# Two product widths, a weight ring, two copies and a sum of squares changed in a two-layer transformer kernel

**Profile.** One profiled execution on the slowest core, in us unless ns is written; L12 is line 12 of the kernel. 1 busy time (PEld: TensorE's weight loads), 2 busy tenths in 40 slices (PEclk: granted clock), 3 DMA queues, 4 the chain that ended last, 5 costly groups with the idle time before them and its releaser, 6 DMA issues.

```text
span 1272.7 us, 21012 instructions
## 1 busy us (share of the span) xinstructions
PE 1203.4 (95%) x8565; PEld 1109.3 (87%) x8565; DVE 791.8 (62%) x1253; ACT 622.7 (49%) x980; POOL 135.0 (11%) x175
## 2 busy tenths in 40 slices
PE   2999998999989999999999889999999988999998
PEld 2999998988788999887789679999989976999997
DVE  6887998766586453555558755555554645655554
ACT  2457623455456454555355664444454655444442
POOL 0200000055030000021105010000000433000000
PEclk9899999999999999999999999999999989999999
DMA  9996779802557466332442435555645324555552
GB/s 323 297 318 197 231 249 308 273 1 87 183 169 242 138 203 192 100 100 100 141 132 76 165 117 185 195 176 189 198 135 164 115 86 133 166 193 174 196 176 90
DMA packets 164960, 219.93 MB, mean 173 GB/s; under 512 B 5884, under 2 KB 135840, under 8 KB 164864
## 3 DMA queue, kind: packets, MB, share of 16 engines
q1 hardware_dynamic: 163840, 216.69, 52.6%
q0 software_dynamic: 1024, 1.90, 0.5%
HBM read 217.53 MB, written 1.05 MB: 172 GB/s over the span
## 4 chain that ended last, share of the span: by engine, by line
PE 72%; DVE 13%; DMA 7%; ACT 5%; issue 2%; SPq 0%; ACTq 0%; DVEq 0%
PE ps L684 11%; PE ps L688 11%; PE ps L685 11%; PE ps L749 6%; PE ps L750 5%; PE ps L754 5%; DMA raw_weights<-in_a_w_in 5%; DVE w_lo L1715 4%; PE ps L727 3%; PE ps L723 3%; PE ps L722 3%; DVE acc L1797 2%; ACT w_hi L1346 2%; PE ps L893 1%; PE ps L992 1%
## 5 line engine op out<-in xcount | busy, mean ns | idle before, releaser
L1715 DVE TENSOR_TENSOR w_lo<-raw_weights,w_hi 128x1024 fp32r<-128x1024 f32 x348 | 428.1, 1241 | 270.7 <-ACT w_hi L1346 269.2
L1346 ACT ACTIVATE w_hi<-raw_weights 128x1024 fp32r<-128x1024 f32 x348 | 362.7, 1056 | 373.8 <-PE ps L688 96.9
L684 PE MATMUL ps<-act_hi,w_hi 128*128 128x256 f32 x1632 | 407.5, 287 | 4.2 <-ACT w_hi L1346 4.0
L685 PE MATMUL ps<-act_lo,w_hi 128*128 128x256 f32 x1632 | 399.9, 283 | 0.0
L684 PEld LDWEIGHTS ps<-act_hi,w_hi 128*128 128x128 f32 x1632 | 312.3, 191 | 11.8 <-issue 8.8
L685 PEld LDWEIGHTS ps<-act_lo,w_hi 128*128 128x128 f32 x1632 | 312.6, 192 | 3.3 <-issue 2.6
L688 PE MATMUL ps<-act_hi,w_lo 128*128 128x256 f32 x1632 | 229.3, 283 | 0.7 <-DVE w_lo L1715 0.6
L688 PEld LDWEIGHTS ps<-act_hi,w_lo 128*128 128x128 f32 x1632 | 210.4, 192 | 1.4 <-DVE w_lo L1715 1.4
L749 PE MATMUL ps<-w_hi,act_hi 128*128 128x512 f32 x328 | 130.9, 399 | 4.7 <-issue 3.3
L750 PE MATMUL ps<-w_hi,act_lo 128*128 128x512 f32 x328 | 129.1, 394 | 0.0
L754 PE MATMUL ps<-w_lo,act_hi 128*128 128x512 f32 x328 | 89.7, 392 | 0.1
(11 more groups left out here) (262 smaller groups left out, 1392.0 us busy)
## 6 DMA issues: line engine op xcount, KB each, us to landing
raw_weights<-in_ffn_w SPq DMA_DIRECT2D x66, 1024.0 KB, 5.1
raw_weights<-in_a_w_in SPq DMA_DIRECT2D x32, 1024.0 KB, 6.2
raw_weights<-in_mod_w SPq DMA_DIRECT2D x24, 1024.0 KB, 5.8
raw_weights<-in_kv_w SPq DMA_DIRECT2D x16, 1024.0 KB, 5.8
raw_weights<-in_b_w_in SPq DMA_DIRECT2D x16, 1024.0 KB, 5.5
raw_weights<-in_od_w_qkv SPq DMA_DIRECT2D x12, 1024.0 KB, 5.2
raw_weights<-in_kv_mod_w SPq DMA_DIRECT2D x8, 1024.0 KB, 5.5
raw_weights<-in_a_w_out SPq DMA_DIRECT2D x8, 1024.0 KB, 4.9
```

Of the source, the lines that this page charges most:

```text
L684: pe.matmul(dst, wh[:, k, :], act_hi[:, base + k, :], start=(k == 0), stop=False)
L685: pe.matmul(dst, wh[:, k, :], act_lo[:, base + k, :], start=False, stop=False)
L1346: act.activation(half_view(w_hi, s), HALVES[s][2], ACT.Copy).then_inc(hi_done, 1)
L1715: dve.tensor_tensor(half_view(w_lo, s), HALVES[s][2], half_view(w_hi, s).bitcast(F32), ALU.subtract).then_inc(lo_done, 1)
```

**Old kernel.**

| | us |
|---|---|
| median of three runs (lowest to highest) | 1276.47 (1275.19 to 1277.43) |
| the profiled execution's own time | 1274.47 |
| its span, first to last instruction | 1272.7 |
| PE busy | 1203.4 (95%), 8565 matmuls |
| DVE busy | 791.8 (62%) |
| ACT busy | 622.7 (49%) |
| POOL busy | 135.0 (11%) |
| mean granted TensorE clock | 0.992 of full |

**Task.**

```
def swiglu(h, w1, w3, w2):
    return (jax.nn.silu(h @ w1) * (h @ w3)) @ w2      # 1024 -> 2816 -> 1024, twice
```

**Patch.**

1. In the feed-forwards, each w1 and w3 half has a unit of its own. The high weights are multiplied by both activation parts in one matmul of 512 columns, high part's result in columns 0 to 255 and low part's in 256 to 511. ACT copies the upper columns to SBUF and DVE adds the lower ones. `act_hi` and `act_lo` become the two halves of one tensor. `fresh_features` stays.
2. `pool_w` leaves the ring and comes by a transfer of its own from POOL's queue.
3. ACT copies `ev_v` without splitting weights first.
4. DVE copies the last stick-breaking keys without splitting weights first.
5. The squares of head units 0 to 15 are split into a rounded high part (a second ACT square) and a low part (a POOL subtraction), and summed by two fp32r matmuls. POOL's four splits of the layer input now stand between these subtractions.

```
-    pieces += [..., ("ev_kv", 0), ("pool_w", 0)]
+    pieces += [..., ("ev_kv", 0)]
-    add("up0", "v" * FC)
+    add("up0", "aavv" + "v" * (2 * FC - 4))
...
-        act_hi = sb("act_hi", [P, 16, T], F32R)
-        act_lo = sb("act_lo", [P, 16, T], F32R)
+        act_both = sb("act_both", [P, 2, 16, T], F32R)
+        act_hi, act_lo = act_both[:, 0], act_both[:, 1]
...
 POOL
+            def low_squares(n):
+                pool.wait_ge(st("hsq_hi"), n + 1)
+                if n >= 1:
+                    pool.wait_ge(st("hssq_ready"), n if n < 8 else n - 1)
+                pool.tensor_tensor(sq_lo(n), h_sq[:, n % 2, :], sq_hi(n).bitcast(F32), ALU.subtract)\
+                    .then_inc(st("hsq_lo"), 1)
+            for n in range(8):
+                low_squares(n)
+                if 1 <= n <= 4:
+                    split_self(n - 1)
+            for i in range(2, HA + 6):
+                if i % 2 == 0 and i <= HA:
+                    low_squares(8 + (i - 2) // 2)
+                if i >= 6:
+                    h = i - 6
+                    if h == KD:
+                        pool.wait_ge(unit_ready, FIRST["q"] + 8)
+                    split_output(h, o_full[:, h % 2, :], st("fx_out"), st("fx_split"), fox_chunk(h))
             pool.wait_ge(st("fx_out"), HA)
+            pool.dma_start(pool_w, a["ev_pool_w_2"][0].rearrange("g c d -> c g d")).then_inc(pool_w_in, 16)
...
 PE
+            def wide_features(bank, s, base):
+                wh, wl = by_k(half_flat(w_hi, s)), by_k(half_flat(w_lo, s))
+                both = bank.rearrange("p (j t) -> p j t", j=2)
+                for k in range(KD):
+                    pe.matmul(both, wh[:, k, :], act_both[:, :, base + k, :], start=(k == 0), stop=False, ...)
+                wait_lo(s)
+                for k in range(KD):
+                    ins = pe.matmul(bank[:, 0:T], wl[:, k, :], act_hi[:, base + k, :], ...)
+                return ins
             def head_square_sums(mat, count):
+                if count < 16:
+                    pe.wait_ge(st("hsq_lo"), count + 1)
...
+                if count < 16:
+                    pe.matmul(square_bank(count), mat, sq_hi(count), start=True, stop=False)
+                    pe.matmul(square_bank(count), mat, sq_lo(count), start=False, stop=True)\
+                        .then_inc(st("hssq_ready"), 1)
+                    return
...
-            n = AT[("pool_w", 0)]
-            wait_loaded(pe, n)
+            pe.wait_ge(pool_w_in, 16)
...
 PE, up(i), after the fresh pair of i == 0
+                    for kind in ("w1", "w1", "w3", "w3")[0 if i else 2:]:
+                        bank = open_unit(f"up{layer}")
+                        s = next_half(kind)
+                        close_unit(wide_features(bank, s, SELF), s)
+                        used(s)
...
 ACT, square_unit
-                act.activation(h_sq[:, n % 2, :], bank, ACT.Square).then_inc(st("hsq_ready"), 1)
+                    act.activation(h_sq[:, n % 2, :], bank, ACT.Square)
+                    act.activation(sq_hi(n), bank, ACT.Square).then_inc(st("hsq_hi"), 1)
...
-            bank = unit_of("ev_v", 0)
+            act.wait_ge(unit_ready, FIRST["ev_v"] + 1)
+            bank = unit_bank(FIRST["ev_v"])
...
 ACT, feed_forward, chunk c >= 2
+                    advance(unit_half[FIRST[f"up{layer}"] + gate_unit(c)] + NSPLIT - 1)
+                    act.wait_ge(unit_ready, FIRST[f"up{layer}"] + gate_unit(c) + 1)
+                    low_half(gate_sum[:, c % 2, :], gate_unit(c), "gate_low")
+                    wait_read(act, f"up{layer}", gate_unit(c))
+                    wait_read(act, f"up{layer}", up_unit(c - 2))
+                    act.activation(silu_a[:, c % 2, :], gate_sum[:, c % 2, :], ACT.Silu).then_inc(st("up_silu"), 1)
+                    if c % 2 == 1:
+                        up_low(c - 1)
+                        up_low(c)
...
 DVE, feed_forward
+                    for d in (c, c + 1) if c % 2 == 0 and c >= 2 else ():
+                        bank = unit_of(f"up{layer}", gate_unit(d))
+                        dve.wait_ge(st("gate_low"), layer * (FC - 2) + d - 1)
+                        dve.tensor_tensor(gate_sum[:, d % 2, :], bank[:, 0:T], gate_sum[:, d % 2, :], ALU.add)\
+                            .then_inc(unit_free["v"], 1)
+                    bank = unit_of(f"up{layer}", up_unit(c))
+                    dve.wait_ge(st("up_low"), layer * FC + c + 1)
+                    dve.tensor_tensor(up_sum[:, c % 2, :], bank[:, 0:T], up_sum[:, c % 2, :], ALU.add)\
+                        .then_inc(st("up_sum"), 1)
...
-                    dve.tensor_tensor(g, bank[:, T:2 * T], silu_a[:, c % 2, :], ALU.mult).then_inc(st("g_full"), 1)
+                    dve.tensor_tensor(g, up_sum[:, c % 2, :], silu_a[:, c % 2, :], ALU.mult).then_inc(st("g_full"), 1)
...
 DVE, stick-breaking
                         if h == 10:
-                            take_keys(3)
+                            dve.wait_ge(unit_ready, FIRST["od_k3"] + 1)
+                            dve.tensor_copy(odk[:, 6:8, :], unit_bank(FIRST["od_k3"]).rearrange(
+                                "p (h t) -> p h t", h=2)).then_inc(unit_free["v"], 1)
```

More of the change, by code:

```diff
@@ L339, in build @@
                 raw_use[n] = (mod_summed, 2 * piece[1] + piece[2] + 1)
-            elif piece[0] != "pool_w":
+            else:
                 raw_use[n] = (lo_done, first_half[n + 1])
@@ L444, in build, with sq_hi, sq_lo @@
         h_r = work[:, 1024:2048].rearrange("p (b n) -> p b n", b=2)
+        def sq_hi(n):
+            place = 4 * ARRAY + (0 if n < 8 else 3072) + 512 * (n % 2)
+            return big_r[:, place:place + 512]
+        def sq_lo(n):
+            place = 4 * ARRAY + (1280 if n < 8 else 2048 + 512 * (n % 2))
+            return big_r[:, place:place + 512]
         f_a, f_b = work[0:HA, 2048:2048 + T], work[0:HA, 2304:2304 + T]
@@ L484, in build, with gate_unit, up_unit @@
         g_full = work[:, 512:1024].rearrange("p (b t) -> p b t", b=2)
+        gate_sum = work[:, 1024:1536].rearrange("p (b t) -> p b t", b=2)
+        up_sum = work[:, 1536:2048].rearrange("p (b t) -> p b t", b=2)
+        def gate_unit(c):
+            return 4 * (c // 2) + c % 2
+        def up_unit(c):
+            return gate_unit(c) + 2
         odq, odk = grid(0, 8), big[:, 0, 2048:4096].rearrange("p (h t) -> p h t", h=8)
@@ L561, in _, with split_self @@
             pool.dma_start(gate[:, :], a["mod_b"][1:2, 2 * D:3 * D].to_broadcast([P, D])).then_inc(gate_b_in, 16)
-            for u in range(4):
+            def split_self(u):
                 pair = slice(2 * u, 2 * u + 2)
@@ L688, in features @@
                     ins = pe.matmul(dst, wl[:, k, :], act_hi[:, base + k, :], start=False, stop=(k == KD - 1))
+                return ins
[3 more added lines that the diff above has]
+                for k in range(KD):
+                    pe.matmul(both, wh[:, k, :], act_both[:, :, base + k, :], start=(k == 0), stop=False,
+                              skip_group_check=True)
+                wait_lo(s)
+                for k in range(KD):
+                    ins = pe.matmul(bank[:, 0:T], wl[:, k, :], act_hi[:, base + k, :], start=False, stop=(k == KD - 1),
+                                    skip_group_check=True)
                 return ins
@@ L970, in _ @@
             for n in range(4):
[L971 removed]
+                project_tokens("v", "kv", KV, (lambda: head_square_sums(ones_r, 7)) if n == 0 else None)
             bank = open_unit("forget")
@@ L1115, in _ @@
                     pe.wait_ge(st("ev_mixed"), g + 1)
-                    ins = pe.matmul(bank[:, j * T:(j + 1) * T], wp[:, g, :], mixed[:, g, :], start=True, stop=True)
+                    ins = pe.matmul(bank[:, j * T:(j + 1) * T], pool_w[:, g, :], mixed[:, g, :], start=True, stop=True)
                 close_unit(ins, half[0] - 1)
-            raw_use[n] = (unit_ready, unit[0])
             pair_rows = [slice(HD2 * e, HD2 * e + HD2) for e in range(2)]
@@ L1504, in square_unit @@
                     act.wait_ge(st("hssq_ready"), n - 1)
-                act.activation(h_sq[:, n % 2, :], bank, ACT.Square).then_inc(st("hsq_ready"), 1)
+                if n >= 16:
+                    act.activation(h_sq[:, n % 2, :], bank, ACT.Square).then_inc(st("hsq_ready"), 1)
+                else:
+                    if n == 8:
+                        act.wait_ge(self_lo, 4)
+                    act.activation(h_sq[:, n % 2, :], bank, ACT.Square)
+                    act.activation(sq_hi(n), bank, ACT.Square).then_inc(st("hsq_hi"), 1)
                 count[0] += 1
```

69 lines of the change are left out of this document (35 added, 34 removed).

**Effect.** Run time went down by 1.5%.

| | before | after |
|---|---|---|
| median (lowest to highest), 4 runs each | 1276.95 us (1275.19 to 1277.76) | 1257.73 us (1256.63 to 1259.27) |
| ratio, with 95% interval | | 0.9846 (0.9829 to 0.9863) |
| the profiled execution, its span | 1274.47, 1272.7 us | 1258.05, 1256.3 us |
| ratio in a second comparison (run e5_again below) | | 0.9897 (0.9877 to 0.9918) |

The kernel is faster, by 19 us in the first comparison and 13 in the second; 1258.6 was forecast. The sum came out right, two of its terms did not.

The account below looks back on a forecast made before the run. TensorE (PE) was taken to bound the kernel, with 72% of the span's chain. Savings of 8.4 + 3.2 + 0.5 + 5.5 + 0.3 = 17.9 us from 1276.47 gave 1258.6 us, range 1253 to 1267.

Parts of the forecast that it names:

- Feed-forward: Feed-forward halves: eight 512-column matmuls at 0.2275 us replace sixteen narrow ones, 0.10 us saved on 84 halves, 8.4 us.
- Rival A: Feed-forward: the wide matmul is paced as two narrow ones, 0.240 us, saving nothing; 1267.0 us; chance 0.10.
- rival D: Feed-forward: PE waits for the ACT and DVE handover in every pair; slower, 1280.6 us at 1 us a pair; chance 0.04.
- Last keys: Stick-breaking, dense half 12: without splits ahead of the key copy, PE's wait and low clock go; 5.5 us, bounds 0 and 5.8.
- Rival B: Stick-breaking, dense half 12: PE waits for something else and the clock falls as before; 1264.1 us; chance 0.10.
- Queries: Query squares: eight sums by two fp32r matmuls, PE not waiting for POOL; 3.2 us saved, bounds 0 and 3.2.
- step that took all eight sums for the path: Query squares: each of the eight sums' 0.395 us counted as saved, 3.2 us in all.
- Keys: Key squares: 3.2 us from shorter sums less 2.7 for two early PE waits for POOL; 0.5 us, bounds -1.9 and 3.2.
- 0.395 saved, 3.2 us for the eight keys: Key squares: two fp32r matmuls (0.455 us) replace one sum of 0.85 us, counted in full for all eight.
- Rival C: Start of the keys: POOL and DVE exclude each other, five subtractions each stop DVE 1.30 us; 1265.1 us; chance 0.08.
- Index: Index values and pool weights: ACT's split wait and PE's 3.38 us wait go; only 0.3 us gained, bounds 0 and 3.4.
- PE will wait for DVE instead: Index stage: DVE's full list still releases PE's output product after the pool, so just 0.3 us is gained.

Follow-up runs that it names:

- e5_again: The changed kernel once more, no edit, for a second profile and comparison with the kernel before; ratio 0.9897 (0.9877 to 0.9918).
- e1: The kernel before with only the wide 512-column feed-forward product, its units, ACT copies and DVE additions; ratio 0.9919 (0.9902 to 0.9936).
- e4: The kernel before with only the last stick-breaking keys copied without the two weight splits ahead; ratio 0.9964 (0.9950 to 0.9979).
- e3: The kernel before with only the pool weights' own transfer and ACT's index-value copy ahead of weight splits; ratio 0.9995 (0.9980 to 1.0010).
- e10: The changed kernel with twelve useless matmuls in the index part, eight and six ahead of key sums 1 and 3; ratio 0.985 (0.9829 to 0.9871).
- e6: The changed kernel with POOL's four layer-input splits back ahead of its first low square; ratio to the kernel before 0.9884 (0.9867 to 0.9902).
- e12: The changed kernel with fp32 key sums and useless matmuls at key 1, in the index part (five moved, one dropped) and seven in the norm; ratio 0.9867.
- e8: The changed kernel with ACT's index-value copy behind the weight split again, pool weights still by their own transfer; ratio 0.9895 (0.9873 to 0.9916).
- e7: The changed kernel with key squares summed by one fp32 product, POOL's four splits ahead, queries in two parts; ratio 0.9876 (0.9858 to 0.9894).
- e9: The changed kernel with twelve useless matmuls in the index part, ahead of the pool product's second half and first logits; ratio 0.9854 (0.9824 to 0.9884).
- e2: The kernel before with only the two-part fp32r squares of the 16 key and query units and POOL's new order; ratio 0.9987 (0.9970 to 1.0005).
- e11: The changed kernel with fp32 key sums, seven useless matmuls ahead of key sum 1 and twelve in the index part; ratio 0.9849 (0.9827 to 0.9871).

**Why the prediction was right in the sum and wrong in two terms.**

- **Feed-forward, forecast 8.4, measured 7.6** (e1: 3.80 a layer, the same in all kernels that have it). The step was right, its size off: the wide matmul starts every 0.230 us, not every 0.2275, so a half saves 0.09 and not 0.10. Rival A (0.240) and rival D (PE waits for the handover) did not come.
- **Last keys, forecast 5.5, measured 5.7** (e4). The turn took 9.35 us, forecast 9.4. Rival B did not come.
- **Queries, forecast 3.2, measured 2.5.** PE never waits for POOL, as forecast. A pair of turns is 0.38 to 0.40 us shorter, and at the eighth sum 2.8 us are gained. Behind it the attention ends in waits for DVE, 2.0 us for 1.7 before, and the last sum's own gain and the 0.3 are lost there. The step that took all eight sums for the path failed in the last.
- **Keys, forecast 0.5, measured a loss** of 1.1 in the pair of profiles, all of it in the norm's clock, and of 1.7 in the means, 1.2 of them from the first key on. Two waits for POOL came, as forecast, but the step "0.395 saved, 3.2 us for the eight keys" failed: up to key 3 the weights' transfers set the pace (ACT waits 5.39 us for one), so what the early sums save is only waited for at the next transfer. In the changed kernel PE reaches the sum of key 3 30.9 us behind the first key unit, for 29.1 before: 1.8 lost. From there to the values it takes 29.3 for 31.2, 1.9 gained, up to 0.39 a sum. In the two-part kernels without work added there PE's first wait was 2.3 to 3.9 us and its second, where one came, 1.5 to 3.0, not 1.3 each. The second step that failed is one I did not take: I priced the waits by their length, not by the clock behind them. From the first key on, six of six such kernels had a low stretch and one of five fp32 ones (e3). At full clock there the balance is about zero: 60.04 us with two-part sums (e10), 59.61 to 60.42 in six kernels with fp32 ones. Rival C did not come in its size, but its mechanism was nearer than I allowed. I read 1.30 us as POOL's time with the memory to itself, and that DVE does not stand still. The row at 359.56 runs beside DVE's subtraction, and the rows of e6 show that DVE loses 1.0 of the 1.2 us that it shares with a POOL subtraction that came first. One slip of the sum changes nothing: two waits of 1.3 us are 2.6, not 2.7.
- **Index, forecast 0.3.** At full clock it is 46.99 (e12) against 47.03 (before), so the early copy is worth nothing in itself: "PE will wait for DVE instead" held. In the means it is a loss of 1.4 us: 49.45 in the six kernels with the change and without added work (after, e3, e5 to e8), 48.02 in the four without it. The step that failed is again the price of the waits without their clock. Where PE waited once for 3.4 to 3.7 us it now waits twice for 1.7 and 1.8. Behind these waits the clock fell in five of the six, and behind the one long wait in three of the four. In e6 to e8 6.8 us of the 10.2 lie there, and 3.4 at the part's end, behind the wait of 2.3 us that all kernels have; there the clock fell in e3, e6, e7, e8 and e9, and in none of the kernels with the old order. With PE kept busy in the two waits the clock held behind them in all four kernels (e9 to e12), and in the whole part in three. Why the new order should lose the clock more often is not settled.
- **The rest of the sum.** 7.6 + 5.7 + 2.5 - 1.7 - 1.4 = 12.7 us, and the medians show 19 and 14. The missing part lies where no edit was meant to act. The start takes 352.2 us in the mean of the four kernels with the old feed-forward (350.29 to 355.41) and 348.7 in the nine others that can be compared (346.63 to 351.98). A weight piece of the first layer took 6.2, 6.2, 6.2 and 6.3 us from issue to landing there, and 5.8 to 6.1 in the kernels with the new one, but 6.3 in e10. That would fit the ratio of e1, too; its own profile, with a start 44 us longer, cannot show it. The two groups overlap, and what in the program does it was not tried: open. So 17.9 came close by luck: a gain that I had not seen, and whose cause is not known, stood in for two losses that I had not seen.

**What to carry to other kernels.**

A saving ahead of a wait for a transfer is no saving: ask of each shorter instruction which wait stands behind it. A wait of TensorE costs its length and then, often, the clock of what follows, here 1.2 us (norm ahead of the keys, 10.72 for 9.53) to 1.3 us (index of e1, e2 and e4) a stretch; useless matmuls in the same place bought that back in these parts, though no whole kernel with them was clearly faster than the changed one. And where two profiles are compared, take the unchanged parts of several kernels first: 1.3 us of what I was about to explain in the index part was the luck of one profile.

**What was not expected of the hardware.**

- The same code behind the same wait ran at either clock. The clearest case is the norm ahead of the keys, where all kernels but e12 wait 1.90 or 1.91 us for ACT: behind it the clock fell in seven of these thirteen profiles and held in six. Before and after (PE, PEld, DVE, ACT, POOL, clock, DMA):

```profile
353.52 0.36 PE L667 MATMUL ps<-act_hi,w_hi 128*128 128x256 f32 x1 [1.91 <-ACT big L1398]
353.50:359.80 6.30, 6.24 (x49) 5.89 (x49) 5.38 (x10) 5.70 (x12) 6.05 (x6) 1.00 0.01 3
```

```profile
350.81 0.35 PE L701 MATMUL ps<-act_both,w_hi 128*128 128x256 f32 x1 [1.91 <-ACT big L1449]
350.80:358.30 7.50, 7.49 (x50) 7.50 (x51) 5.95 (x11) 6.49 (x12) 0.00 (x0) 0.77 0.01 2
```

- In these parts the low clock came behind waits of 1.7 to 3.9 us or did not. What decides is open. The Trainium skill, TensorE: Matmul & The Clock Gate, section HAM oscillation — how this bites in real kernels, has waits of TensorE throw its clock back; the runs with added matmuls agree.
- The 25 matmuls added in e12 made neither part in which they stand longer than in e7, and against e11 two parts got shorter by more: 10.72 to 9.52 us from the norm's first unit to the first key unit, and 47.55 to 46.99 in the index part.
